# MoE slot lists by batched fp32r one-hots over 16 token tiles, with token ids by ScalarE and three reordered steps

**Profile.** The page is one execution under the profiler, slowest core; times in us unless marked ns, Lnnn a source line. Parts: engine busy times, 40 slices in busy tenths (PEclk is TensorE's granted clock), DMA queues, the critical chain, the costliest instruction groups (busy, mean ns, idle before and its releaser), DMA issues.

```text
span 1762.3 us, 25737 instructions
## 1 busy us (share of the span) xinstructions
PE 1663.2 (94%) x8031; PEld 1369.1 (78%) x8032; DVE 994.0 (56%) x1269; ACT 639.1 (36%) x926; POOL 302.6 (17%) x465
## 2 busy tenths in 40 slices
PE   6999999999996899999469999999999999999997
PEld 3588888988886687887358888888887888888885
DVE  1445455566668777773765763836585845362322
ACT  2511172222314765662313632525254623241100
POOL 0000010121111010111011322322233322222121
PEclk9999999999998899998569999999999999999998
DMA  8655434345547244332355594666668664422110
GB/s 311 237 202 173 173 112 102 94 101 126 98 104 203 81 154 143 108 108 74 153 181 205 194 351 140 229 227 216 246 219 314 237 263 179 138 83 78 60 60 24
DMA packets 141255, 286.39 MB, mean 163 GB/s; under 512 B 13920, under 2 KB 73360, under 8 KB 141200
## 3 DMA queue, kind: packets, MB, share of 16 engines
q1 hardware_dynamic: 111040, 187.07, 32.8%
q0 software_dynamic: 30160, 98.59, 16.3%
HBM read 235.27 MB, written 58.20 MB: 167 GB/s over the span
## 4 chain that ended last, share of the span: by engine, by line
PE 44%; DVE 3%; DMA 2%; issue 2%; DVEq 0%; ACT 0%; POOL 0%; POOLq 0%
PE bank L1405 13%; PE bank L1407 13%; PE bank L1406 13%; PE bank L1400 2%; PE bank L1465 1%; PE bank L1429 1%; DMA acc<-out_dram,aidx 1%; DMA out_dram<-acc,sidx 1%; DMA xg<-h_scratch,idx 0%; DVE wi_l L1265 0%; DVE acc L1574 0%; DVE xT_l L1551 0%; DMA rb<-in_router_bias_dram 0%; DVE ysb L1571 0%; DVE hid L1564 0%
## 5 line engine op out<-in xcount | busy, mean ns | idle before, releaser
L1405 PE MATMUL bank<-wi_h,xT_h 128*128 128x512 f32 x752 | 298.7, 397 | 6.7 <-issue 5.0
L1407 PE MATMUL bank<-wi_h,xT_l 128*128 128x512 f32 x752 | 294.4, 391 | 0.0
L1406 PE MATMUL bank<-wi_l,xT_h 128*128 128x512 f32 x752 | 293.8, 391 | 0.0
L511 PE MATMUL bank<-hT_h,w_h 128*128 128x512 f32 x512 | 203.8, 398 | 0.0
L513 PE MATMUL bank<-hT_h,w_l 128*128 128x512 f32 x512 | 199.5, 390 | 0.0
L512 PE MATMUL bank<-hT_l,w_h 128*128 128x512 f32 x512 | 199.5, 390 | 0.0
L1564 DVE SCALAR_TENSOR_TENSOR hid<-gate,w_slot,bank 128x512 f32<-128x512 f32 x47 | 35.1, 746 | 242.7 <-ACT gate L1493 242.7
L1405 PEld LDWEIGHTS bank<-wi_h,xT_h 128*128 128x128 f32 x752 | 141.9, 189 | 36.0 <-issue 7.9
L1407 PEld LDWEIGHTS bank<-wi_h,xT_l 128*128 128x128 f32 x752 | 141.8, 189 | 30.6
L1406 PEld LDWEIGHTS bank<-wi_l,xT_h 128*128 128x128 f32 x752 | 142.1, 189 | 28.5
L1265 DVE TENSOR_TENSOR wi_l<-wi,wi_h 128x1024 fp32r<-128x1024 f32 x128 | 150.8, 1222 | 11.4 <-ACT wi_h L1283 3.9
(11 more groups left out here) (248 smaller groups left out, 2977.7 us busy)
## 6 DMA issues: line engine op xcount, KB each, us to landing
wi<-in_moe_w_in_dram SPq DMA_DIRECT2D x128, 512.0 KB, 6.1
wo<-in_moe_w_out_dram SPq DMA_DIRECT2D x64, 512.0 KB, 5.6
w1r<-in_conv_w_pw_dram SPq DMA_DIRECT2D x32, 512.0 KB, 4.3
ada<-in_w_ada_dram SPq DMA_DIRECT2D x7, 2048.0 KB, 11.1
uv<-in_w_ada_dram SPq DMA_DIRECT2D x5, 2048.0 KB, 8.3
u_scratch<-misc POOLq DMA_DIRECT2D x32, 256.0 KB, 2.6
uv<-u_scratch SPq DMA_DIRECT2D x64, 128.0 KB, 4.6
out_dram<-uv POOLq DMA_DIRECT2D x16, 512.0 KB, 5.2
```

The source lines that it names most:

```text
L511: pe.matmul(ps, a_h, b_h, start=first, stop=False)
L1405: pe.matmul(ps, a_h, b_h, start=first, stop=False)
L1406: pe.matmul(ps, a_h, b_l, start=False, stop=False)
L1407: return pe.matmul(ps, a_l, b_h, start=False, stop=last)
```

**Starting point.**

- median of 3 runs: 1767.51 us (1761.4 to 1768.2)
- profiled execution, its own time: 1764.12 us
- span of the profiled execution: 1762.3 us
- mean granted TensorE clock, share of full: 0.963
- TensorE matmul busy: 1663.2 us, 94%
- VectorE busy: 994.0 us, 56%
- ScalarE busy: 639.1 us, 36%
- GpSimd busy: 302.6 us, 17%

**Computes.**

```python
scores = sigmoid(xt @ router_w)                    # (2048, 16)
biased = scores + router_bias
# best of 4 groups of 4 experts by its top-2 sum, then the top 2 experts in it
w = take(scores, expert); w = w / sum(w)
flat_e = expert.reshape(-1)                        # 4096 (token, expert) pairs
order = argsort(flat_e); tok = order // 2
gate, up = split(ragged_dot(xt[tok], w_in, sizes)) # D_EXPERT = 512
y = ragged_dot(silu(gate) * up, w_out, sizes) * w
out = x + g2 * scatter_add(y, tok)
```

**Change tried.**

- The one-hots of all 32 pairs are built by five VectorE operations on whole arrays (`eq` 128x1536, `sel_row` in two halves of 128x2048, `sel_tile` parts 1 and 2 of 128x1536 each, beside two small ones that split the weight into a high and a low part), in buffers that lie where `wi_l` and `wo_l` are later written.
- The token id part, `sel_tile` part 0, is made by 16 ScalarE activations of 128x96 elements.
- The 32 matmuls take fp32r operands with 144 moving columns (id, high weight, low weight) instead of fp32 ones with 96; the two matmuls with zeros and the loops with register counters are gone.
- The seven operations for the expert of each row tile (`cmp_t` to `fresh_i`) stand behind the one-hots.
- `tok_i` is made first of what is read from `ps_r`, and GpSimd's first gather waits for it alone; the other engines wait for `row_i` too.
- The loads of expert 1 wait for the first gather to have landed.

```diff
-            wi_h, wi_l = mb("wi_h", [P, KD, 2 * DE], F32R), mb("wi_l", [P, KD, 2 * DE], F32R)
-            wo_h, wo_l = mb("wo_h", [P, KE, D], F32R), mb("wo_l", [P, KE, D], F32R)
+            wi_h, wo_h = mb("wi_h", [P, KD, 2 * DE], F32R), mb("wo_h", [P, KE, D], F32R)
+            at_s = (nc.sbuf_base + 31) // 32 * 32
+            wi_l, wo_l = mb("wi_l", [P, KD, 2 * DE], F32R), mb("wo_l", [P, KE, D], F32R)
...
-            sel_row = mb("sel_row", [P, 2, 2, P])
-            sel_tile = mb("sel_tile", [P, 2, 2, 2, MTP])
+            NV = 3
+            sel_row = nc.alloc_sbuf_tensor_at("sel_row", [P, 2 * NT, P], F32R, offset=at_s)
+            sel_tile = nc.alloc_sbuf_tensor_at("sel_tile", [P, 2 * NT, NV, MTP], F32R, offset=at_s + 8 * NT * P)
+            eq = nc.alloc_sbuf_tensor_at("eq", [P, 2 * NT, MTP], F32, offset=at_s + 8 * NT * (P + NV * MTP))
+            w_hi, w_lo = mb("w_hi", [P, 2, NT], F32R), mb("w_lo", [P, 2, NT])
...
                 load_expert(sp, 0, first=True)
+                sp.wait_ge(xg_in, 16)
                 with sp.Fori(1, E) as e:
                     load_expert(sp, e)
...
                 gather(pool, 2)
+                pool.wait_ge(lists, 2)
                 gather_rows_out(pool, 0, first=True)
...
-                pe.matmul(ps_r[:, 0:2 * MTP], zeros[:], zeros[:, 0:2 * MTP], start=True, stop=False, skip_group_check=True)
-                with pe.Fori(0, NT // 2) as n:
-                    for j in range(2):
-                        for w in range(2):
-                            pe.wait_ge(sel_done, 12 * n + 6 * j + 3 * w + 3)
-                            pe.matmul(ps_r[:, 0:2 * MTP], sel_row[:, j, w, :],
-                                      sel_tile[:, j, w, :, :].rearrange("p a m -> p (a m)"), start=False, stop=False,
-                                      skip_group_check=True).then_inc(sel_used, 1)
-                pe.matmul(ps_r[:, 0:2 * MTP], zeros[:], zeros[:, 0:2 * MTP], start=False, stop=True,
-                          skip_group_check=True).then_inc(tok_full, 1)
-                pe.wait_ge(lists, 1)
+                for w in range(2):
+                    pe.wait_ge(sel_done, 4 + w)
+                    if w == 0:
+                        pe.wait_ge(ids_done, NT)
+                    for n in range(w * NT, (w + 1) * NT):
+                        last = pe.matmul(ps_r[:, 0:NV * MTP], sel_row[:, n, :], sel_tile[:, n, :, :].rearrange("p a m -> p (a m)"),
+                                         start=n == 0, stop=n == 2 * NT - 1)
+                last.then_inc(tok_full, 1)
+                pe.wait_ge(lists, 2)
...
-                act.wait_ge(lists, 1)
+                act.wait_ge(sel_done, 1)
+                act.wait_ge(mconst, 10)
+                by_w = [t.rearrange("p (w n) m -> p w n m", w=2) for t in (eq[:], sel_tile[:, :, 0, :])]
+                for n in range(NT):
+                    act.activation(by_w[1][:, :, n, :], by_w[0][:, :, n, :], ACT.Copy, scale=tokid[:, n:n + 1]).then_inc(ids_done, 1)
+                act.wait_ge(lists, 2)
...
-            def one_hots(dve, n, first=False):
-                for j in range(2):
-                    if not first:
-                        dve.wait_ge(sel_used, 4 * n - 2 + 2 * j)
-                    for w in range(2):
-                        dve.tensor_scalar(sel_row[:, j, w, :], iota_p[:], lo_f[:, w, bass.ds(2 * n + j, 1)], None,
-                                          ALU.is_equal).then_inc(sel_done, 1)
-                        dve.tensor_scalar(sel_tile[:, j, w, 0, :], iota_t[:], hi_f[:, w, bass.ds(2 * n + j, 1)],
-                                          tokid[:, bass.ds(2 * n + j, 1)], ALU.is_equal, ALU.mult).then_inc(sel_done, 1)
-                        dve.tensor_scalar(sel_tile[:, j, w, 1, :], iota_t[:], hi_f[:, w, bass.ds(2 * n + j, 1)],
-                                          w_tok[:, w, bass.ds(2 * n + j, 1)], ALU.is_equal, ALU.mult).then_inc(sel_done, 1)
...
-                then(dve.tensor_tensor(cmp_t[:], cum[:].unsqueeze(1).to_broadcast([P, MTP, E]),
-                                       iota_t[:].unsqueeze(2).to_broadcast([P, MTP, E]), ALU.is_le))
-                then(dve.tensor_reduce(texp[:], cmp_t[:], AX_X, ALU.add))
-                then(dve.tensor_scalar(texp[:], texp[:], float(E - 1), None, ALU.min))
-                then(dve.tensor_copy(texp_i[:], texp[:]))
-                then(dve.memset(fresh_f[:], 1.0))
-                then(dve.tensor_tensor(fresh_f[:, 1:MTP], texp[:, 1:MTP], texp[:, 0:MT], ALU.not_equal))
-                then(dve.tensor_copy(fresh_i[:], fresh_f[:]))
...
-                one_hots(dve, 0, first=True)
-                with dve.Fori(1, NT // 2) as n:
-                    one_hots(dve, n)
+                wide_m = [P, 2 * NT, MTP]
+                def of_slot(ap, n):
+                    return ap.rearrange("p w n -> p (w n)").unsqueeze(2).to_broadcast([P, 2 * NT, n])
+                dve.tensor_tensor(eq[:], iota_t[:].unsqueeze(1).to_broadcast(wide_m), of_slot(hi_f[:], MTP), ALU.is_equal).then_inc(sel_done, 1)
+                rows = [iota_p[:].unsqueeze(1).to_broadcast([P, NT, P]), of_slot(lo_f[:], P)]
+                dve.tensor_tensor(sel_row[:, 0:NT, :], rows[0], rows[1][:, 0:NT, :], ALU.is_equal).then_inc(sel_done, 1)
+                then(dve.tensor_copy(w_hi[:], w_tok[:]))
+                then(dve.tensor_tensor(w_lo[:], w_tok[:], w_hi[:].bitcast(F32), ALU.subtract))
+                dve.wait_ge(sel_done, 1)
+                dve.tensor_tensor(sel_tile[:, :, 1, :], eq[:], of_slot(w_hi[:].bitcast(F32), MTP), ALU.mult).then_inc(sel_done, 1)
+                dve.tensor_tensor(sel_tile[:, :, 2, :], eq[:], of_slot(w_lo[:], MTP), ALU.mult).then_inc(sel_done, 1)
+                dve.tensor_tensor(sel_row[:, NT:2 * NT, :], rows[0], rows[1][:, NT:2 * NT, :], ALU.is_equal).then_inc(sel_done, 1)
+                then(dve.tensor_tensor(cmp_t[:], cum[:].unsqueeze(1).to_broadcast([P, MTP, E]),
+                                       iota_t[:].unsqueeze(2).to_broadcast([P, MTP, E]), ALU.is_le))
+                then(dve.tensor_reduce(texp[:], cmp_t[:], AX_X, ALU.add))
+                then(dve.tensor_scalar(texp[:], texp[:], float(E - 1), None, ALU.min))
+                then(dve.tensor_copy(texp_i[:], texp[:]))
+                then(dve.memset(fresh_f[:], 1.0))
+                then(dve.tensor_tensor(fresh_f[:, 1:MTP], texp[:, 1:MTP], texp[:, 0:MT], ALU.not_equal))
+                then(dve.tensor_copy(fresh_i[:], fresh_f[:]))
                 dve.wait_ge(tok_full, 1)
+                then(dve.tensor_scalar(tok_f[:], ps_r[:, 0:MTP], -1.0, 0.0, ALU.add, ALU.max))
+                dve.tensor_copy(tok_i[:], tok_f[:]).then_inc(lists, 1)
+                then(dve.tensor_scalar(pad_f[:], ps_r[:, 0:MTP], 0.5, float(2 * S), ALU.is_lt, ALU.mult))
+                then(dve.tensor_tensor(pad_f[:], pad_f[:], tok_f[:], ALU.add))
                 then(dve.tensor_copy(w_slot[:], ps_r[:, MTP:2 * MTP]))
-                then(dve.tensor_scalar(tok_f[:], ps_r[:, 0:MTP], -1.0, 0.0, ALU.add, ALU.max))
-                then(dve.tensor_scalar(pad_f[:], ps_r[:, 0:MTP], 0.5, float(2 * S), ALU.is_lt, ALU.mult))
-                then(dve.tensor_copy(tok_i[:], tok_f[:]))
-                then(dve.tensor_tensor(pad_f[:], pad_f[:], tok_f[:], ALU.add))
+                then(dve.tensor_tensor(w_slot[:], w_slot[:], ps_r[:, 2 * MTP:3 * MTP], ALU.add))
                 dve.tensor_copy(row_i[:], pad_f[:]).then_inc(lists, 1)
```

More of the change, by code:

```diff
@@ L1177, in kernel_program @@
             tokid = mb("tokid", [P, NT])
-            zeros = mb("zeros", [P, P])
             acc = mb("acc", [P, D])
@@ L1227, in kernel_program @@
             mconst, rb_in = ms("mconst"), ms("rb_in")
-            sc_done, route, both_done, rank_full, sel_done, sel_used = ms("sc_done"), ms("route"), ms("both_done"), ms("rank_full"), ms("sel_done"), ms("sel_used")
+            sc_done, route, both_done, rank_full, sel_done, ids_done = ms("sc_done"), ms("route"), ms("both_done"), ms("rank_full"), ms("sel_done"), ms("ids_done")
             tok_full, lists = ms("tok_full"), ms("lists")
@@ L1357, in _ @@
                 pool.memset(ones[:], 1.0).then_inc(mconst, 1)
-                pool.memset(zeros[:], 0.0).then_inc(mconst, 1)
                 pool.memset(onesE[:], 1.0).then_inc(mconst, 1)
@@ L1452, in _ @@
             def _(pe):
-                pe.wait_ge(mconst, 11)
+                pe.wait_ge(mconst, 10)
                 pe.wait_ge(both_done, 1)
@@ L1596, in first_max @@
                     then(dve.tensor_tensor(dst, t, wide, ALU.is_equal))
-                dve.wait_ge(mconst, 11)
+                dve.wait_ge(mconst, 10)
                 dve.wait_ge(rb_in, 16)
@@ L1683, in _ @@
                 make_lo(dve, "out", 0)
-                dve.wait_ge(lists, 1)
+                dve.wait_ge(lists, 2)
                 split_lo(dve, "in", 1)
```

**Outcome.** New time over old: 0.9905, so faster.

| | before | after |
|---|---|---|
| median of 3 runs | 1767.51 us (1761.4 to 1768.2) | 1746.98 us (1744.84 to 1747.85) |
| ratio of after to before, 95% interval | | 0.9905 (0.9878 to 0.9931) |
| profiled execution, own time / span | 1764.12 / 1762.3 us | 1744.84 / 1743.1 us |
| mean granted TensorE clock | 0.963 | 0.970 |

The account below looks back on a forecast made before the run. A serial chain from router to first expert tile was taken to bound this stretch; one-hots 5.5 to 6 us, lists 1 and gather 3 sum to about 10 us of 1767.5, giving 1757 us, between 1751 and 1764.

Parts of the forecast that it names:

- the chain bounds this stretch: Router to first expert tile: one serial chain, with TensorE nearly full behind it, so time lost comes off the end almost one for one.
- One-hots: Between router and lists: whole-array one-hots, with expert operations hidden behind TensorE, turn 20.5 + 3.1 us into about 18, gaining 5.5 to 6.
- the price of the 32 fp32r matmuls: Matmuls summing the one-hots: at the old 0.31 us per record at half clock, 32 fp32r ones take 10 us.
- Lists: After the one-hot sums: the token list comes after two small operations instead of six, gaining 1 us.
- gather: First gather, before its transposes: 7.64 us beside expert 1's weight loads; without those loads, 3 us gained.
- the loads start about where they did relative to the first tile: Expert 1's weight loads: they start about where they did relative to the first tile, so the tile loop should not starve.
- Hiding the expert operations: Expert operations from cmp_t to slot_of, 3.1 us, placed after the one-hots: they hide behind TensorE.
- The way to the other side: fp32r matmuls at 0.5 us gain nothing; expert 1's late weights stall 6 us against 4 us gained: about 1769 us.

**Why the measured gain was twice the forecast.**

**The main cause.** Cut each execution in three: the front, up to the first routing operation; the stage, from there to the first product of the first expert tile; and the loop, up to the end. The change shortens the stage, a serial chain, from 58.7 us to 45.1, and 45.2 in a second trace: 13.6 us. The loop behind it is full and shows no change beyond its scatter (856 to 861 us in eight traces, 858.1 and 856.2 with the whole change, 857.1 before), so the stage's gain comes off the end. The rest of the 20.5 us between the medians is not shown to be the change's. The same changed kernel in 6 more runs lay 16.0 us below 17 runs of the kernel before (ratio 0.9910, 0.9878 to 0.9941). Taken together, 9 runs after average 1749.0 us and 48 before 1765.4, 16.4 apart, with standard deviations of 5.1 and 4.0 us from run to run. From these the difference is uncertain by 1.8 us (one standard error), so the 2.8 us over 13.6 are within the scatter, and that nothing else is in them was not settled.

| kernel | front | stage | loop | stage gained | medians apart |
|---|---|---|---|---|---|
| before | 846.5 | 58.7 | 857.1 | | |
| loads' wait alone | 842.9 | 55.6 | 859.9 | 3.1 | 2.9 |
| batched one-hots alone | 843.1 | 52.8 | 860.5 | 5.9 | 4.2 |
| all but the batched one-hots | 843.6 | 53.0 | 857.2 | 5.7 | 9.2 |
| all but the moved expert operations | 843.7 | 48.1 | 861.0 | 10.6 | 7.9 |
| all but the loads' wait | 846.1 | 45.9 | 856.2 | 12.8 | 14.0 |
| whole change | 839.9 | 45.1 | 858.1 | 13.6 | 20.5 |
| whole change again | 851.5 | 45.2 | 856.2 | 13.5 | 16.0 |

(The loads' wait is the wait of expert 1's weight loads for the first gather.) The front holds the same code in every row, and its length follows the granted clock between 600 and 830 us: 0.98 where it took 839.9 to 843.7 us, 0.96 where it took 846.1 and 846.5, 0.93 where it took 851.5.

**That the chain bounds this stretch, and its gain comes off the end.** Right. Every stage above moved with what was done to it, and the tiles behind it kept their spacing: the third tile's first product came 35.6 us behind the first tile's both before and after. The whole times agree with the stages less closely, to within 3.5 us but for the 20.5 us of three runs each (last two columns), so a part of 3 us is shown by its stage and not by the whole time.

**One-hots, forecast at 5.5 to 6 us with the hidden expert operations.** Right in mechanism, too small: the two together gave 9.4 us (24.4 to 15.0 us). VectorE's five wide operations came out as estimated, 1.76 and 2.29 us for 1.8 and 2.3, and the matmuls started 7.8 us behind the first for a forecast of 8. The step that failed is the price of the 32 fp32r matmuls. It was taken from the old fp32 ones, 0.31 us a record at half clock, or 10 us; they took 0.222 us each, 7.1 us in all, at the same granted clock of 0.50. And the 0.31 us was not TensorE's price: VectorE, busy for 19.32 of those 20.12 us, needed 0.62 us for the three operations of a pair, and the pair's matmul left two records. It was VectorE's pace, and what TensorE takes when it need not wait could not be read there.

What sets the 0.222 us is argued and not isolated, as no run varied the columns: both the weight loads (6.90 us) and the matmuls (7.10) were busy throughout. But in the front 16 fp32 records of 16 columns follow each other at 0.113 us at clock 1.00, about half of 0.222 at twice the clock, so fewer columns were no faster, which points to the load. The Trainium skill, page "TensorE: Matmul & The Clock Gate", section "LDWEIGHTS (loading the stationary operand)", gives P/1.2 ns for a load of P columns, 107 ns for 128. Doubled for half clock, an estimate by that page is 213 ns, and this trace agrees with 0.216 us a load (6.90 us over 32).

The rest of the miss is the base: the old one-hots took 21.4 us up to the read of their sums, and 20.5 were counted. How much of the gain is the batching's and how much fp32r's was not run. An estimate: with fp32 the batched matmuls would leave 64 records, 14.2 us if they go at 0.222 us each too, behind 7.8 us of VectorE, or 6.0 without the weight's low part. That is 20 to 22 us against the 21.4 before, so by this estimate batching without fp32r gains next to nothing by itself.

**Lists 1 us, gather 3 us.** The sum, 4 us, was measured at 4.2. It was divided otherwise: 1.7 us from the lists and 2.5 from the gather. Of the 1.7, VectorE's shorter way to the token list is 0.95 us, as forecast, and the other 0.8 is GpSimd's copy of the index, 0.99 us before and 0.21 after. The two parts overlap as well: the loads' wait is worth 3.1 us in the old order and 0.8 us with the token list first, since the gather is then sent 1.1 us ahead of the first load.

**That the loads start about where they did relative to the first tile.** Wrong for the first of them, and harmless: the first load of expert 1 was sent 12.2 us ahead of the first tile's first product before and 3.4 us ahead after. The last of the eight `wi` loads was sent by 4.7 us behind that product in both.

**Hiding the expert operations.** Right that they hide wholly, 3.0 us lost when they were put back ahead. But this is bought by the batched one-hots: with the old ones only 1.4 us of it hides, as VectorE was what the sums waited for. Batched one-hots alone gave 5.9 us and all the rest alone 5.7; together they gave 13.6, and not 11.6.

**The way to the other side: fp32r at 0.5 us a matmul, and a second expert stalled by its late weights.** Did not come. A matmul took 0.222 us. The first product of the third tile, the first with expert 1's weights, came 35.6 us behind the first tile's in both kernels, with TensorE never idle just ahead of it.

**The range, 1751 to 1764.** It failed by the 3.6 us that the stage gained beyond the forecast 10, and by scatter on top. With the stage's gain of 13.6 us the kernel lands near 1752 from a base of 1765, an estimate just inside. The three runs before ranged from 1761.4 to 1768.2 us, but in 48 runs the kernel before ranged from 1757.0 to 1773.3 us, and the changed one in 9 from 1743.1 to 1758.5. The three runs after happened to be among the short ones; the 6 later ones, with a median of 1750.1, also lie below 1751, by 1 us.

**What to carry to other kernels.**

Here 96 small operations that handed over in turns to TensorE took VectorE 20 us, and seven that build the same, with the token ids left to ScalarE, took 10 us; TensorE then ran dense for 7.1 us, and beside it opened idle time into which side work fitted. Before a row is used as an engine's price, see whether that engine set the pace in it: the 0.31 us of the old matmuls was VectorE's. Before a difference of 1% is put down to a change, cut both traces at shared instructions and see how much of it lies where the code is the same.

**What the runs showed of the hardware.**

- In the front, where the granted clock is 1.00 for most of the time, it fell to half, 1.2 GHz, for about 3.4 us at a time while TensorE never idled. In the trace of the changed kernel with the longer front such a fall came right behind the 16 fp32 matmul records of 16 columns that end at about 670 us; in the other trace of the same kernel the same group, at 671 us, had none. Fronts of the same code ran from 839.9 to 851.5 us. What decides it in one execution stays open.
- A GpSimd instruction that began just behind the start of VectorE's run of `wi_l` subtractions took some 0.8 us longer. Before the change that was the copy of `idx`, 0.99 us against 0.18 us for the next one. After it the copy was through in 0.21 us, and the send of the gather met the first subtraction instead: 1.84 us against 0.98 us for the next send. The copy took 0.99 us in all three traces with the old order of the lists, and the send 1.61 to 1.85 us in all five with the token list first. So about 0.7 us moved from the list to the gather and were not saved, which is most of why the gather took 5.3 us and not the 4.7 measured with the loads' wait alone. The Trainium skill, page "GPSIMD Engine Reference", section "1. Specifications", says that GpSimd shares its SBUF interfaces with VectorE and names instructions with two SBUF inputs, as these subtractions are, as a case of contention. These rows agree with it, but no run took the subtractions away to show it.
- VectorE on two fp32 operands took 1.76 us for 1536 elements a partition and 2.29 us for 2048. The Trainium skill, page "VectorE: DVE Perf Modes", section "The TRN2 errata", gives (N + 151)/0.96 ns for an fp32 add of two tensors of N elements, which makes 1757 and 2291 ns; this trace agrees, with comparisons and products.
